# Gates of all blocks for tokens 128 to 255 by indirect transfers, with the router's choice for these tokens made first

### Which function is being tuned?

```python
def peer(xn, wq, subkeys, u, v):          # xn: 256 x 1024, u and v: 16384 x 1024
    def chunk_fn(xc):                     # 128 tokens
        q = (xc @ wq).reshape(PEER_CHUNK, PEER_HEADS, 2, PEER_QDIM // 2)
        sc = jnp.einsum('thpd,pkd->thpk', q, subkeys)
        sv, si = lax.top_k(sc, PEER_TOPK)
        cand = sv[:, :, 0, :, None] + sv[:, :, 1, None, :]
        cv, ci = lax.top_k(cand.reshape(PEER_CHUNK, PEER_HEADS, PEER_TOPK * PEER_TOPK), PEER_TOPK)
        i1 = jnp.take_along_axis(si[:, :, 0], ci // PEER_TOPK, axis=-1)
        i2 = jnp.take_along_axis(si[:, :, 1], ci % PEER_TOPK, axis=-1)
        e = i1 * PEER_NKEYS + i2
        g = jax.nn.softmax(cv.astype(jnp.float32), axis=-1)
        act = jax.nn.gelu(jnp.einsum('td,thkd->thk', xc, u[e]))
        return jnp.einsum('thk,thkd->td', g * act, v[e])
```

### What was edited?

- Tokens 128 to 255 take the gates of all 128 blocks from the array in HBM. G groups are left for tokens 0 to 127 alone: 32 beside the u tiles 64 to 127 (one to two tiles), 32 beside the first v tiles, as before. `gate_block` multiplies for 128 blocks in place of 64, one to each v tile, from the first v tile on.
- The indirect transfers are still 128 (one for each head and place of the 16 chosen), as are their drains every 16.
- The router works through the heads of tokens 128 to 255 first, heads 0 and 1 of them by u tile 9 and the other six by tile 26, with weights and addresses of their own, and then through those of tokens 0 to 127. Instructions over all 16 head-and-token-half units become three over 2, 6 and 8 of them; the exponentials of ScalarE come in three places, each between two table loads.
- GpSimd sends the transfers in runs between its own sums and picks: 42 of them until the last pick, and 86 behind it.
- SyncE waits for all 128 transfers after the first four `v` loads.
- PE transposes one half of the tokens for the G groups instead of two.

```diff
-NGRP = T // 4
-NGRP_V = P // 4
+NGRP = P // 4
+GT = UNROLL // 2
 HALF = NBLK // 2
 GRING = 4
 EARLY = 7
-TILES_KEYS, TILES_PAIRS = 14, 25
-TILES_NUMBERS = ROUTER - 2 - TILES_KEYS - TILES_PAIRS
+EXP_AT = (8, 20, 51)
 
...
-            stream(v_d, N_PRE + NBLK, 0, HALF)
+            for m in range(GRING):
+                sp.wait_ge(lo_done, splits(N_PRE + NBLK + m - RING + 1))
+                load(splits(N_PRE + NBLK + m) % RING, v_d[m])
+            sp.wait_ge(scattered, 16 * 16 * NH)
+            for m in range(GRING):
+                sp.dma_start(gring[:, m, :], gate_tiles[m]).then_inc(gate_in[m], 16)
+            def v_and_gates(i, j):
+                sp.wait_ge(lo_done, i * UNROLL + splits(N_PRE + NBLK + GRING + j - RING + 1))
+                load(splits(N_PRE + NBLK + GRING + j) % RING,
+                     v_d[bass.ds(i * UNROLL + (GRING + j), 1)].rearrange("a p c -> (a p) c"))
+                sp.wait_ge(S("gated"), i * UNROLL + (j + 1))
+                sp.dma_start(gring[:, j % GRING, :], gate_tiles[bass.ds(i * UNROLL + (GRING + j), 1)].rearrange(
+                    "a p t -> (a p) t")).then_inc(gate_in[j % GRING], 16)
+            each_tile(sp, HALF - GRING, v_and_gates)
             sp.wait_ge(S("h_saved"), 16 * TB)
             sp.wait_ge(tile_used, N_PRE + NBLK + T // 32)
             for b in range(TB):
                 sp.dma_start(h[:, b, :], out_d[b * P:(b + 1) * P, :]).then_inc(S("h_back"), 16)
-            sp.wait_ge(scattered, 16 * 16 * NH)
...
-            each_tile(sp, HALF - GRING, v_and_gates)
+            each_tile(sp, HALF, lambda i, j: v_and_gates(i, HALF - GRING + j))
...
-                for b in range(TB):
-                    m = pe.transpose(bank[6][:, w * T + b * P:w * T + (b + 1) * P], src[:, b * P:(b + 1) * P], ident)
+                m = pe.transpose(bank[6][:, w * P:(w + 1) * P], src[:, 0:P], ident)
             m.then_inc(S("keysT"), 1)
-            pe.wait_ge(S("router"), 1)
-            for b in range(TB):
-                m = pe.transpose(bank[7][:, b * P:(b + 1) * P], chosen_w[:, b * P:(b + 1) * P], ident)
-            m.then_inc(S("routerT"), 1)
+            pe.wait_ge(S("router"), 3)
+            pe.transpose(bank[7][:, 0:P], chosen_w[:, 0:P], ident).then_inc(S("routerT"), 1)
             for j in range(ROUTER, HALF):
                 u_tile(0, j, 0)
             def g_and_u(i, j):
-                g_group(i, j, UNROLL)
+                if j % 2 == 0:
+                    g_group(i, j // 2, GT)
                 u_tile(i, j, HALF)
-            each_tile(pe, NGRP, g_and_u)
-            g_group(0, NGRP, UNROLL)
+            each_tile(pe, HALF, g_and_u)
+            g_group(0, NGRP, GT)
 
...
+                    g_group(i, NGRP + 1 + j // 2, GT)
                 v_tile(i, j, 1)
             v_tile(0, 0, 0, first=True, parts=1)
-            each_tile(pe, 2 * NGRP_V - 4, g_and_v)
-            g_group(0, NGRP + NGRP_V - 1, UNROLL // 2)
-            each_tile(pe, NBLK - 3 - (2 * NGRP_V - 4), lambda i, j: v_tile(i, j, 1 + 2 * NGRP_V - 4))
+            each_tile(pe, HALF - 4, g_and_v)
+            g_group(0, 2 * NGRP - 1, GT)
+            each_tile(pe, NBLK - 3 - (HALF - 4), lambda i, j: v_tile(i, j, 1 + HALF - 4))
...
+            def w_hi_gated(i, b):
+                act.wait_ge(S("gated"), i * UNROLL + (b + 1))
+                w_hi(i, b)
...
+            def weights_exp(z, b, c0, c1):
+                act.preload_act_table_set(LN_EXP)
+                act.wait_ge(S("router_d"), z + 1)
+                of_heads = gwt[:, c0 * 16:c1 * 16]
+                act.activation(of_heads, of_heads, ACT.Exp, scale=rs2[:, b:b + 1]).then_inc(S("router_exp"), 1)
+                act.preload_act_table_set(GELU)
+            def u_steps(j0, j1):
+                for j in range(j0, j1):
+                    u_step(0, j)
+            u_steps(0, EXP_AT[0])
+            weights_exp(0, 1, NH, NH + 2)
+            u_steps(EXP_AT[0], EXP_AT[1])
+            weights_exp(1, 1, NH + 2, 2 * NH)
+            u_steps(EXP_AT[1], EXP_AT[2])
+            weights_exp(2, 0, 0, NH)
+            u_steps(EXP_AT[2], ROUTER - 2)
...
+            act.wait_ge(S("weighed"), 1 + NGRP)
             w_hi_tokens(0, 0, "whi_tokens")
-            loop_hi(0, N_PRE + 2 * HALF - 2 + SPLIT)
-            squares_b(0, NGRP, UNROLL)
-            relu_b(0, NGRP, UNROLL)
-            act.wait_ge(S("weighed"), 1 + NGRP)
+            act.wait_ge(S("gated"), 1)
             w_hi_tokens(0, 1, "whi_done")
-            for b in range(1, SPLIT - 1):
-                w_hi(0, b)
-            squares_b(0, NGRP + 1, UNROLL)
-            relu_b(0, NGRP + 1, UNROLL)
+            w_hi_gated(0, 1)
             gelu_pair(0, HALF - 1, HALF)
...
+            def v_step(i, j):
+                w_hi_gated(i, HALF + j)
+                loop_hi(i, V0 + HALF + j + 1)
+            each_tile(act, HALF - 4, v_step_g)
+            for m in range(HALF - 2, HALF):
+                w_hi_gated(0, m)
+                loop_hi(0, V0 + m + 1)
+            act.wait_ge(S("weighed"), 1 + 2 * NGRP)
+            each_tile(act, HALF - 1, v_step)
+            w_hi_gated(0, NBLK - 1)
 
...
+            def keys_ready():
+                dve.wait_ge(dve_step, own[0])
+                dve.memset(smx[:, 0:1], 0.0).then_inc(S("keys_chosen"), 1)
+            def place(c):
+                return (c - NH) % (2 * NH)
+            def choose_pairs(c, tile):
                 cc = (c, c + 1)
                 c16 = [slice(z * 16, z * 16 + 16) for z in cc]
-                dve.wait_ge(S("pair_sums"), c + 2)
+                dve.wait_ge(S("pair_sums"), place(c) + 2)
                 ops = top16([(stg[cc[x] % 4], cval[:, c16[x]], pair_col[:, c16[x]]) for x in range(2)], 256)
                 chains(ops[:-2])
-                spread(TILES_KEYS + (TILES_PAIRS * (c + 1)) // 16)
+                spread(tile - 1)
                 dve.wait_ge(dve_step, own[0])
                 for op in ops[-2:]:
                     op().then_inc(S("pairs_chosen"), 1)
-                spread(TILES_KEYS + (TILES_PAIRS * (c + 2)) // 16)
-            dve.wait_ge(S("pairs_chosen"), 16)
-            link(dve.tensor_scalar(pair_row, pair_col, 4, None, ALU.logical_shift_right))
-            link(dve.tensor_scalar(pair_col, pair_col, 15, None, ALU.bitwise_and))
-            dve.tensor_copy(caf, pair_row)
-            dve.tensor_copy(cbf, pair_col)
-            link(dve.tensor_copy(tki, key_at))
+                spread(tile)
...
+            def from_best(c0, c1):
+                dve.tensor_tensor(g3[:, c0:c1], cv3[:, c0:c1], cv3[:, c0:c1, 0:1].broadcast_to([P, c1 - c0, 16]),
+                                  ALU.subtract).then_inc(S("router_d"), 1)
...
+            def numbers(c0, c1, tile0, tile1):
...
+                for c in range(c0, c1):
+                    if place(c) >= 2:
+                        dve.wait_ge(S("key_numbers"), 2 * (place(c) - 1))
+                    for side, pl in enumerate((caf, cbf)):
+                        dve.tensor_tensor(eq[c % 2][side], places,
+                                          pl[:, c * 16:c * 16 + 16].unsqueeze(2).broadcast_to([P, 16, 16]),
+                                          ALU.is_equal).then_inc(S("placed"), 1)
+                    spread(tile0 + ((tile1 - tile0) * (c - c0 + 1)) // (c1 - c0))
+                    if c > c0:
+                        sum_picked(c - 1)
+                sum_picked(c1 - 1)
+                dve.wait_ge(S("key_numbers"), 2 * (place(c1 - 1) + 1))
+            def weights(z, c0, c1):
+                sums, ones = smx[:, c0:c1], smx[:, 16 + c0:16 + c1]
+                dve.wait_ge(S("router_exp"), z + 1)
+                link(dve.tensor_reduce(sums, g3[:, c0:c1], AXX, ALU.add))
+                link(dve.reciprocal(ones, sums))
+                dve.tensor_tensor(w3[:, c0:c1], g3[:, c0:c1], ones.unsqueeze(2).broadcast_to([P, c1 - c0, 16]),
+                                  ALU.mult).then_inc(S("router"), 1)
+            def addresses(c0, c1):
+                of_heads = slice(c0 * 16, c1 * 16)
+                link(dve.scalar_tensor_tensor(caf[:, of_heads], i1f[:, of_heads], 128.0, i2f[:, of_heads], ALU.mult, ALU.add))
+                dve.tensor_scalar(chosen_at[:, c0 * 16 - P:c1 * 16 - P], caf[:, of_heads], float(P), tok_at,
+                                  ALU.mult, ALU.add).then_inc(S("chosen"), 1)
+            keys_ready()
+            spread(1)
+            choose_keys(0)
+            sc_out(NH - 1)
+            spread(2)
+            dve.wait_ge(S("sc_out"), NH)
+            choose_keys(2 * NH - 1)
+            keys_ready()
+            spread(3)
+            choose_pairs(NH, 6)
+            from_best(NH, NH + 2)
+            numbers(NH, NH + 2, 6, 9)
+            weights(0, NH, NH + 2)
             dve.wait_ge(S("cleared"), 16 * 16)
-            link(dve.scalar_tensor_tensor(caf[:, P:2 * P], i1f[:, P:2 * P], 128.0, i2f[:, P:2 * P], ALU.mult, ALU.add))
```

(231 more changed lines are left out.)

37 lines of the change are left out of this document (8 added, 29 removed).

### What does the profiler show before the change?

The page is one execution under the profiler, slowest core; times in us unless marked ns, Lnnn a source line. Parts: engine busy times, 40 slices in busy tenths (PEclk is TensorE's granted clock), DMA queues, the critical chain, the costliest instruction groups (busy, mean ns, idle before and its releaser), DMA issues.

```text
span 1036.3 us, 21770 instructions
## 1 busy us (share of the span) xinstructions
PE 1028.7 (99%) x6945; PEld 936.3 (90%) x6945; DVE 846.6 (82%) x1673; ACT 677.7 (65%) x1283; POOL 337.7 (33%) x227
## 2 busy tenths in 40 slices
PE   8999999999999999999999999999999999999998
PEld 7798889999999999999999999988888888888887
DVE  6767886788999879999999999998888876666665
ACT  5456776665544444488988889877777764545453
POOL 0010321008102117667867688777700000000000
PEclk9999999999999999999999999999999999999999
DMA  8664555655455555566666666677755566666663
GB/s 340 250 224 154 188 181 183 196 187 187 154 191 182 180 186 182 182 171 157 161 162 157 152 158 161 143 184 183 174 174 179 182 232 207 210 222 212 220 214 123
DMA packets 80256, 194.01 MB, mean 187 GB/s; under 512 B 25296, under 2 KB 33616, under 8 KB 80208
## 3 DMA queue, kind: packets, MB, share of 16 engines
q1 hardware_dynamic: 59328, 184.79, 53.7%
q0 software_dynamic: 20736, 8.46, 7.3%
q10 hardware_dynamic: 144, 0.14, 0.1%
HBM read 182.81 MB, written 10.55 MB: 187 GB/s over the span
## 4 chain that ended last, share of the span: by engine, by line
PE 98%; DVE 0%; DMA 0%; ACT 0%; issue 0%; ACTq 0%; DVEq 0%
PE bank L889 33%; PE bank L831 12%; PE bank L833 12%; PE bank L832 12%; PE bank L844 4%; PE bank L385 2%; PE bank L386 2%; PE bank L387 2%; PE bank L451 2%; PE bank L771 2%; PE bank L455 1%; PE bank L467 1%; PE bank L468 1%; PE bank L469 1%; PE bank L748 1%; PE bank L749 1%
## 5 line engine op out<-in xcount | busy, mean ns | idle before, releaser
L1200 ACT ACTIVATE hi<-raw 128x1024 fp32r<-128x1024 f32 x253 | 268.2, 1060 | 248.5 <-PE bank L889 132.3
L1676 DVE TENSOR_TENSOR lo<-raw,hi 128x1024 fp32r<-128x1024 f32 x253 | 318.5, 1259 | 106.5 <-ACT hi L1200 106.2
L831 PE MATMUL bank<-xhi,hi 128*128 128x256 f32 x1024 | 292.9, 286 | 0.0
L833 PE MATMUL bank<-xhi,lo 128*128 128x256 f32 x1024 | 290.0, 283 | 0.0
L832 PE MATMUL bank<-xlo,hi 128*128 128x256 f32 x1024 | 289.7, 283 | 0.0
L1992 POOL DMA_INDIRECT gate_d<-chosen_w,chosen_at x128 | 234.9, 1835 | 72.3 <-issue 48.3
L831 PEld LDWEIGHTS bank<-xhi,hi 128*128 128x128 f32 x1024 | 196.6, 192 | 0.0
L832 PEld LDWEIGHTS bank<-xlo,hi 128*128 128x128 f32 x1024 | 196.3, 192 | 0.0
L833 PEld LDWEIGHTS bank<-xhi,lo 128*128 128x128 f32 x1024 | 196.1, 191 | 0.0
L889 PE MATMUL bank<-hi,auxh 128*128 128x512 f32 x504 | 157.4, 393 | 1.0 <-DVE auxl L1863 0.9
L889 PE MATMUL bank<-hi,auxl 128*128 128x512 f32 x504 | 155.6, 390 | 0.0
(11 more groups left out here) (393 smaller groups left out, 1559.6 us busy)
## 6 DMA issues: line engine op xcount, KB each, us to landing
raw<-u_d SPq DMA_DIRECT2D x128, 512.0 KB, 3.3
raw<-v_d SPq DMA_DIRECT2D x128, 512.0 KB, 3.3
raw<-wpre_d SPq DMA_DIRECT2D x70, 512.0 KB, 4.3
gate_d<-big POOLq DMA_DIRECT2D x16, 512.0 KB, 5.2
big<-wpre_d SPq DMA_DIRECT2D x8, 512.0 KB, 7.9
gring<-gate_d SPq DMA_DIRECT2D x64, 64.0 KB, 2.9
gate_d<-chosen_w,chosen_at POOLq DMA_INDIRECT x128
big<-x_d SPq DMA_DIRECT2D x4, 256.0 KB, 4.2
```

What stands on the lines that cost most here:

```text
L831: pe.matmul(out, wh, xhi[:, k, :], start=(k == 0), stop=False)
L833: m = pe.matmul(out, wl, xhi[:, k, :], start=False, stop=(k == KT - 1))
L1200: act.activation(hi[:, slot(n), :], raw[:, splits(n) % RING, :], ACT.Copy).then_inc(hi_done, 1)
L1676: dve.tensor_tensor(lo[:, slot(n), :], raw[:, splits(n) % RING, :], hi[:, slot(n), :].bitcast(F32), ALU.subtract).then_inc(lo_done, 1)
```

### What were the times without the change?

| | |
|---|---|
| time, median of 3 runs (lowest to highest) | 1037.93 us (1037.75 to 1038.24) |
| profiled execution: its time, its span | 1038.22 us, 1036.3 us |
| TensorE (PE) matmul busy | 1028.7 us, 99% |
| VectorE (DVE) / ScalarE (ACT) / GpSimd (POOL) busy | 846.6 (82%) / 677.7 (65%) / 337.7 us (33%) |
| chain of waits that ended last | PE 98% |
| moved by DMA | 194.01 MB, mean 187 GB/s |

### Faster or slower?

The kernel now needs 3.2% more time.

The changed kernel takes 1070.95 us (median of 4 runs, 1070.13 to 1072.78) beside 1038.09 us for the kernel before on the same chip: a ratio of 1.0318, interval 1.0301 to 1.0336. It is slower by 3.2%.

A forecast was written before the change was run, and what follows sets the result against it. TensorE was taken to bound the kernel everywhere the change acts. 1037.9 - 13.3 (work leaving TensorE) + 2 (stalls and waiting picks) gave 1026.6 us; predicted 1026.5 us, range 1023 to 1034.

The forecast's parts named there:

- the price of the 64 added gate products: VectorE, first 64 v tiles: one 0.284 us product each; busy 86.4 of 100 us becomes 96, so 1 us of stalls.
- The 32 groups taken off TensorE: TensorE's queue: 32 G groups leave at 0.40 us each, a gain of 12.8 us.
- the 86 transfers behind the last pick: From near 445 us they need 200 us, ending near 647; gates in time by about 15 us.
- the 678 worked back from the first product: First v tile before the change: 855.6 less 61 tiles of 2.9 us; near 665 us after it.
- The picks behind transfers: GpSimd's queue: picks wait behind transfers, which VectorE then TensorE may feel; 1 us more.
- the strongest case against: 42 transfers between sums and picks, 90 us of queue; a fourth reaching TensorE, 22 us, gives 1047 us; slower 0.09.

### Why was the prediction wrong?

The forecast was 1026.5 us, faster by 1.1%; the kernel took 1070.95 us, slower by 3.2%.

- **The main cause.** In the changed kernel VectorE makes the gate product of a block (its multiplication by the gates from HBM) behind the low split of a weight tile, and ScalarE needs it at once: it copies that block next, before it splits another weight tile. The kernel before had the product one tile earlier. The engines now wait for each other in turn: 3.39 us a v tile beside G groups and 2.95 us without, where the kernel before took 2.97 and 2.72. The v tiles and the end took 42.4 us more. With the products one tile earlier and nothing else changed the kernel took 1026.23 us, with the same work; with the product one tile later in the kernel before it took 1052.82 us in place of 1038.08.
- **The step that failed** was the price of the 64 added gate products, 0.284 us each: "I take 1 us of stalls". In its place stood 42.4 us. It weighed the busy share of an engine (86 of 100 us, so 96 with them) and didn't ask in what order the new products, the copies that wait for them and the splits stand in their queues. The code had the answer: where the kernel before calls `gate_block(i, j + GRING)`, the changed one calls `gate_block(i, j + SPLIT)`, and in its last v steps `w_hi_gated` comes ahead of `loop_hi`. VectorE was in fact less busy than before in the slow stretch from 700 to 780 us, 64.1 of 80 us (80%) against 68.7, and still set the pace. The busy estimate itself was fair: with the product earlier VectorE was busy 74.0 of 80 us (92%) in that stretch, and TensorE 80.00.
- **The loss also sat where nothing was added.** In the v tiles without G groups both kernels do the same work. The prediction put no cost there; they took 14.6 us more.
- **The 32 groups taken off TensorE** were put at 12.8 us, 0.40 us each. The stage that lost them went from 213.9 to 199.4 us: 14.5 us, 0.45 each. The 0.40 is 3.31 us for a tile with its group less 2.90 us for one without, and the 1570 matmuls in 190 us behind the 2.90 are short of some records: 419 in 50 us (300 to 350 us) give 2.86. So the step was right and its size a little low.
- **The transfers.** It was forecast that the 86 transfers behind the last pick need 200 us, end near 647 us and leave the gates about 15 us to spare. The pace was right: they started at 454.3 us and the last one at 652.8. But they began 9 us later than the 445 us that was read off the kernel before (and 445 and 200 are 645, not 647). The first gate loads were issued at 656.4 us and took 1.7 to 2.1 us each; the first product ran at 660.8, so the margin was between 2 and 3 us. The first v matmul began at 660.1 us after a wait of 0.4. The first v tile had lain at 669.2 us before, not at the 678 worked back from the first product.
- **The picks behind transfers** were priced at 1 us, and the strongest case against put 22 us on them. The stage up to the first G group took 5.4 us more in the changed kernel, by another way. TensorE was idle for 1.9 us of the 4 us from 304 us, behind VectorE's low split, and for 1.6 us more from 354 to 366 us. Both times the chain is VectorE's own router work: the first time reductions, weights and addresses of the first two heads and the next search, with no low split from 300.2 to 305.5 us (ScalarE's table loads around the first exponential, 1.28 us each, had delayed the low split before them); the second time the same for the other six heads and the search for the keys. GpSimd's transfers are in neither chain. A lower granted clock after the first stall (0.79 from 304 to 312 us) did the rest, by an estimate some 1.7 us: 30 matmuls fewer than before from 300 to 350 us, at 0.12 us each, less the idle time. This was read from the trace; no run took it apart.
- **Luck in an agreement.** The kernel with the products one tile earlier came out at 1026.23 us, next to the 1026.5 forecast. That is in part luck: the groups were worth 1.7 us more than forecast, and the stage up to the first G group was 3.9 us longer than before (459.2 against 455.3) where 1 us had been put. The loss in the v tiles was the only large term, and it had been put at 1 us.

The Trainium skill's page "PSUM — Partial Sum Buffer" (Engine vs sequencer instructions) says that the queues of ScalarE and VectorE are strict first-in, first-out. The trace agrees: ScalarE's high split at 951.68 us had to stand behind the copy, which had idled 1.58 us for the product, though the high split doesn't need that product. With ScalarE's high split put ahead of the copy the v tiles without G groups took 176.7 us in place of 191.8 (177.2 before the change), and those with G groups 204.2 in place of 206.6; the whole took 1051.91 us. So the order inside a step is part of the loop's period.

### What carries over to other kernels?

When a change puts a hand-over between two engines into a pipelined loop, write down the ring: each instruction, what it waits for, and how many steps ahead of its use it runs. Add up a ring that closes within one step (3.39 and 2.95 us here, against 2.97 and 2.72 with TensorE as the limit) before looking at busy shares, as an engine that is busy 80% of the time can set the pace. A hand-over placed one step earlier, in the same code, was worth 44.7 us in 1071.

### What did the runs show of the hardware?

In the changed kernel TensorE stands idle for 1.88 us shortly before 307 us, and the granted clock fell there in some runs and not in others. These are the stretches from 304 to 308 and from 308 to 312 us of the changed kernel, of the one with the products earlier, and of the one with the copy behind, whose programs are the same there:

```profile
304.00:308.00 4.00, 2.12 (x14) 1.94 (x13) 4.00 (x11) 1.54 (x2) 3.69 (x2) 0.84 0.19 14
308.00:312.00 4.00, 4.00 (x27) 4.00 (x27) 4.00 (x15) 0.54 (x1) 3.70 (x4) 0.73 0.97 302
```

```profile
304.00:308.00 4.00, 2.12 (x18) 1.94 (x17) 4.00 (x13) 1.71 (x3) 3.19 (x2) 1.00 0.13 6
308.00:312.00 4.00, 4.00 (x35) 4.00 (x35) 4.00 (x12) 1.02 (x1) 3.69 (x3) 1.00 0.66 201
```

```profile
304.00:308.00 4.00, 2.12 (x19) 1.94 (x17) 4.00 (x14) 1.91 (x3) 2.98 (x2) 1.00 0.17 23
308.00:312.00 4.00, 4.00 (x21) 4.00 (x22) 4.00 (x12) 0.00 (x0) 3.69 (x3) 0.57 0.72 206
```

The clock is the third number from the end. With the same idle time, and 4.00 of the 4 us before it busy in all three, the first kernel had 27 matmuls in the second stretch at a mean of 0.73 and the third had 21 at 0.57, against 35 at full clock in the second kernel; the first kernel's chain shows matmuls 0.21 us apart up to 310.3 us and 0.12 us after it, the 1.2 and the 2.4 GHz level. At 0.12 us apiece, 8 to 14 fewer matmuls are 1 to 1.7 us, and they make a part of the 1.5 us by which the first G group differed between the changed kernel (460.7) and the one with the products earlier (459.2). The 1.6 us of idle time that the changed kernel has in pieces from 354 to 366 us was followed by no fall (1.00).
